# Two expert layers on one core: the down weights of the first one's rounds move from SP's DMA queue to ACT's

### Which function is being tuned?

```python
for e in range(N_EXPERTS):                       # 32
    hidden = jax.nn.silu(t @ w_gate[e]) * (t @ w_up[e])      # w_gate, w_up: 1024 x 256
    y = y + combine[:, e:e + 1] * (hidden @ w_down[e])       # w_down: 256 x 1024
```

### Which lines change?

SP no longer issues the down weights of rounds 1 to 7. ACT does: after `quad_act` of a round it issues the four down halves of the next one, and for round 7 the four quarters in 2 KB rows. It needs no wait of its own: the `yg` copy before it has waited until PE had read the down weights whose places are filled. SP now issues G and U only, and goes from U7 straight to the second block's pieces. Round 0, and the extra rounds that only an overfull expert would need, stay as they were.

```diff
-                for i in range(AHEAD, HALVES):
+                for i in range(AHEAD, 8):
                     sp.wait_ge(used1, i + 1)
                     expert_half(1, i)
...
             first_quads()
-            for i in range(HALVES):
+            for i in range(8):
                 if i >= AHEAD:
                     sp.wait_ge(used1, HALVES + i + 1)
                 expert_half(2, i)
-            with sp.Fori(3, NQ - 1) as q:
-                quad(q, q)
-            last_quad()
+            with sp.Fori(3, NQ) as q:
+                quad(q, q, 8)
...
-            with act.Fori(0, NQ) as q:
+            def down_halves(q):
+
+                for i in range(8, HALVES):
+                    src = w_down[0][q * 4 + i - 8:q * 4 + i - 7] if isinstance(q, int) else w_down[0][bass.ds(q * 4 + (i - 8), 1)]
+                    act.dma_start(half_place(i, q), src.rearrange("a (p k) n -> p (a k n)", p=P)).then_inc(piece1[i], 16)
+
+            def last_down():
+
+                src = w_down[0][4 * (NQ - 1):4 * NQ].rearrange("a (p c) n -> p a c n", p=P)
+                for i in range(8, HALVES):
+                    c, n = (i - 8) // 2, (i - 8) % 2
+                    act.dma_start(half_place(i, NQ - 1).rearrange("p (a n) -> p a n", a=4),
+                                  src[:, :, c, n * 512:(n + 1) * 512]).then_inc(piece1[i], 16)
+
+            quad_act(0)
+            down_halves(1)
+            with act.Fori(1, NQ - 2) as q:
                 quad_act(q)
+                down_halves(q + 1)
+            quad_act(NQ - 2)
+            last_down()
+            quad_act(NQ - 1)
```

More of the change, by code:

```diff
@@ L588, in first_quads, with quad @@
                     expert_half(1, i)
-                for i in range(AHEAD, HALVES):
+                for i in range(AHEAD, 8):
                     sp.wait_ge(used1, i + 1)
                     expert_half(1, i)
-            def quad(q, it):
-                for i in range(HALVES):
+            def quad(q, it, pieces):
+                for i in range(pieces):
                     sp.wait_ge(used1, (it - 1) * HALVES + i + 1)
                     expert_half(q, i, it)
[L598 to L608, removed]
             first_quads()
-            for i in range(HALVES):
+            for i in range(8):
                 if i >= AHEAD:
@@ L623, in _ @@
                     with sp.Fori(0, NQ) as q:
-                        quad(q, r * NQ + q)
+                        quad(q, r * NQ + q, HALVES)
                 sp.wait_ge(more_done1, 1)
```

### Where does the old version spend its time?

The page is one execution under the profiler, slowest core; times in us unless marked ns, Lnnn a source line. Parts: engine busy times, 40 slices in busy tenths (PEclk is TensorE's granted clock), DMA queues, the critical chain, the costliest instruction groups (busy, mean ns, idle before and its releaser), DMA issues.

```text
span 1886.5 us, 21868 instructions
## 1 busy us (share of the span) xinstructions
PE 1740.7 (92%) x9516; PEld 921.3 (49%) x9516; DVE 449.2 (24%) x772; ACT 198.6 (11%) x338; POOL 42.2 (2%) x126
## 2 busy tenths in 40 slices
PE   7888987677999999999999999999999999998778
PEld 5678664343854444548563444444454444432233
DVE  2766532111731000037331100111001001110003
ACT  2342121111121000010210000000000000000001
POOL 5002000000000000000000000000000000000000
PEclk9989999888999999999999999999999999999999
DMA  7031569999664332452459999899999999999991
GB/s 272 3 135 48 207 249 421 422 422 406 248 225 178 134 134 67 173 204 71 168 209 395 384 384 403 320 376 414 414 401 414 412 412 392 405 414 414 413 402 59
DMA packets 136507, 548.23 MB, mean 291 GB/s; under 512 B 7585, under 2 KB 12818, under 8 KB 109282
## 3 DMA queue, kind: packets, MB, share of 16 engines
q1 hardware_dynamic: 133280, 540.67, 72.6%
q0 software_dynamic: 1664, 5.05, 0.7%
q10 hardware_dynamic: 1474, 1.19, 0.2%
HBM read 543.51 MB, written 1.05 MB: 289 GB/s over the span
## 4 chain that ended last, share of the span: by engine, by line
PE 78%; DMA 13%; DVE 4%; ACT 2%; SPq 2%; issue 1%; DVEq 0%; ACTq 0%
PE ps L2028 15%; PE ps L2035 9%; PE ps L2062 7%; DMA ring<-in_w_down 7%; DMA ring<-in_exp_w 6%; PE ps L1724 4%; PE ps L2070 4%; PE ps L1896 4%; PE ps L1872 4%; PE ps L1911 4%; PE ps L1777 3%; PE ps L1663 2%; PE ps L1435 2%; PE ps L1842 1%; PE ps L1810 1%; PE ps L1554 1%
## 5 line engine op out<-in xcount | busy, mean ns | idle before, releaser
L2028 PE MATMUL ps<-ring,xT 128*128 128x512 f32 x672 | 292.8, 594 | 1.5 <-DVE xT L2878 0.8
L2035 PE MATMUL ps<-ring,xT 128*64 128x512 f32 (+3 forms) x1536 | 226.6, 480 | 16.8 <-DMA ring<-in_exp_w 16.8
L2028 PEld LDWEIGHTS ps<-ring,xT 128*128 128x128 f32 x672 | 126.4, 190 | 162.4 <-issue 160.2
L2035 PEld LDWEIGHTS ps<-ring,xT 128*64 128x64 f32 (+1 forms) x1536 | 86.4, 128 | 148.3 <-issue 113.2
L2062 PE MATMUL ps<-ring,work 128*128 128x512 f32 x336 | 150.8, 601 | 3.1 <-DMA ring<-in_exp_w 3.1
L2929 DVE TENSOR_TENSOR work<-work,ps 128x512 f32<-128x512 f32 (+3 forms) x32 | 38.4, 1201 | 461.0 <-PE ps L2028 300.4
L2070 PE MATMUL ps<-ring,work 128*64 128x512 f32 (+1 forms) x672 | 113.6, 524 | 11.5 <-DMA ring<-in_exp_w 11.5
L2062 PEld LDWEIGHTS ps<-ring,work 128*128 128x128 f32 x336 | 62.6, 192 | 79.4 <-issue 79.4
L1191 ACT ACTIVATE work<-ps 128x512 f32<-128x512 f32 (+3 forms) x32 | 21.2, 661 | 632.0 <-PE ps L2035 323.0
L1641 PE MATMUL ps<-ring,work 128*32 128x256 f32 x976 | 64.8, 413 | 22.0 <-DMA ring<-in_w_up 20.9
L1896 PE MATMUL ps<-ring,xT 128*128 128x512 f32 (+1 forms) x192 | 80.6, 574 | 3.6 <-ACT xT L1084 3.6
(11 more groups left out here) (522 smaller groups left out, 1567.4 us busy)
## 6 DMA issues: line engine op xcount, KB each, us to landing
ring<-in_exp_w SPq DMA_DIRECT2D x168, 2048.0 KB, 15.7
ring<-in_w_up SPq DMA_DIRECT2D x32, 1024.0 KB, 18.6
ring<-in_w_down SPq DMA_DIRECT2D x32, 1024.0 KB, 18.5
ring<-in_dense_w SPq DMA_DIRECT2D x15, 2048.0 KB, 8.3
ring<-in_w_gate SPq DMA_DIRECT2D x29, 1024.0 KB, 18.1
ring<-in_w_in SPq DMA_DIRECT2D x6, 2048.0 KB, 14.3
ring<-in_w_in SPq DMA_DIRECT2D x8, 1104.0 KB, 16.4
ring<-in_w_out SPq DMA_DIRECT2D x4, 2048.0 KB, 12.1
```

Of the source, the lines that this page charges most:

```text
L2028: ins = mm(ps[:, bank + b, :], slots_k(m, k), w[:, i, b * 512:(b + 1) * 512], start=start, stop=stop)
L2035: ins = mm(ps[n * j:n * (j + 1), bank, 0:c], slots_k(m, k), columns, start=start, stop=stop, tile_position=(0, n * j))
```

### How long did it take before?

| | |
|---|---|
| median of 3 runs | 1893.38 us (1892.94 to 1893.44) |
| the profiled execution's own time | 1888.26 us |
| its span in the trace | 1886.5 us |
| mean granted PE clock | 0.974 |
| PE busy, share of the span | 92% |
| first experts, first gate matmul to last scatter | 255.8 to 470.0 us |
| DMA queues: q1 (SP), q10 (ACT), q0 (POOL) | 540.67, 1.19, 5.05 MB |

### What did the forecast say?

The DMA engines, full at 422 GB/s in the first experts, were taken as the bound. Terms 0 + 0 + 8.2 (foreign packets beside D7) + 2.0 (clock) = +10.2 us on 1893.4 gave 1903.6 us, range 1894 to 1912.

### Faster or slower?

The kernel needs nearly the same time, 0.38% more.

The changed kernel takes 1901.75 us (median of 7 runs, 1897.04 to 1904.40), the one before 1893.32 us (7 runs, 1892.48 to 1894.96). The medians are 8.4 us apart. The ratio, worked out from all the runs and not from the two medians, is 1.0038, 95% interval 1.0026 to 1.0051: 7.2 us slower, 4.9 to 9.7. Forecast were 1903.6 us, a range of 1894 to 1912, and "slower".

A forecast was written before the change was run, and what follows sets the result against it.

The forecast's parts named there:

- The rounds: First experts: D and U land together, DMA stays full at about 422 GB/s, PE waits 5 to 10 us a round; cost 0.
- D6's end: Round 6 on PE: D6's matmuls end at 439.3 to 444.4 us, before the change at 438.87.
- The share of two queues: DMA engines: two queues are served one packet for one, whatever the size; D7 gets a fifth of the bytes beside U7.
- equal bytes: Rival for U7 and D7: queues share bytes equally, both land at 464; +9.8 us, the same 1903; chance 0.10.
- dearer small packets: Rival: small packets of two queues cost more than those of one, adding 7.2 us; 1908 to 1913, chance 0.15.
- The term of 8.2 us: Last round: 96 of D7's packets per engine alternate with strangers, packets of the mixer's first weights, costing 8.2 us.
- The two waits of 5 us: End of the last round: PE waits some 5 us before each of D7's last two quarters.
- First issued, first served: Rival: ACT's transfers hardly overtake or get overtaken, D7 lands as before plus 1 us; 1892 to 1897, chance 0.15.
- ACT: 0: ACT's issue of the down weights: four issues end before the silu is wanted and cost nothing on the path.
- the 1 us of copy: On ACT the issues come after the `yg` copy, so D starts 1 us later than SP would issue it.
- The clock: After the waits, D7's last quarter and the scatter run at a lowered clock: 2.0 us, bounds 0 and 4.8.
- The sum: Whole kernel: 0 + 0 + 8.2 + 2.0 = +10.2 us, 1903.6 us on the median, 0.54% slower.

The follow-up runs named there:

- e1: The changed kernel with only round 7's four down quarters (D7) issued by SP behind U7 as before: 1894.53 us, ratio 1.0013.
- e2: The kernel before with only D7's four quarters issued on ACT's queue: 1899.71 us, ratio 1.0036.
- e4: The kernel before with only D7 on ACT's queue, as four ordinary halves in 8 KB rows read by PE in one piece: 1903.69 us, ratio 1.0051.
- e7: The changed kernel run again as it is, for a second trace: 1901.38 us, ratio 1.0043.
- e3: The changed kernel with the second block's first weights held back until D7's third quarter has landed: 1896.40 us, ratio 1.0013.
- e6b: The kernel before with D7's quarters on ACT, plus 1 and 7 idle matmuls before PE's waits for the last two quarters: 1903.60 us, ratio 1.0049.
- e6: The kernel before with D7's quarters on ACT, plus 2 and 15 idle matmuls before PE's waits for the last two quarters: 1908.78 us, ratio 1.0082.

### Why was the prediction right, point by point?

**The rounds: right in the main.** D and U share the queues, the DMA engines lose nothing (422 GB/s in the slices, 421 in e1), and by e1 the rounds cost little beside a late end. But PE waited 9.6 us for D1 and then for U 13.3, 1.7, 5.7 and 9.8 us, where I had said 5 to 10 in each round, and D was not always read at once behind U: 3.6 and 1.0 us more went to waits for it.

**D6's end: a little low.** I said 439.3 to 444.4 us. Counted from before's first gate matmul it is 445.9 in the first trace and 443.3 in the second. The first one has both U6 and D6 at a low clock, 6.09 and 5.32 us, and I had allowed for one.

**The share of two queues: right as a rule.** One packet for one, shown at sizes 8 and 2, 2 and 2, 8 and 8 KB. The equal bytes I gave a chance of 0.10 to are ruled out by e2 and e4, dearer small packets by e2 and e7.

**The term of 8.2 us: right for e2, too large here.** It took 96 foreign packets per engine. In e2, with D6 on time, there are 95, and the quarter is 8.3 us late. In the changed kernel the late D6 also delays G7's read, hence SP's issue of the strangers: 22 and 57 on average met D7, and the last quarter was 3.4 and 6.9 us late. The sentence "each microsecond by which it starts later than that costs the sum little" was wrong in its reason: a late D6 takes strangers away. The wait that keeps them out gives back 4.7 us of 7.2. e3, with no strangers at all, is still 2.5 us over before (0.8 to 4.4), and the sum had nothing for that. Its one trace does not show where: it is 0.9 us longer between the marks and 0.9 shorter behind them. Whether D6's lateness is the cause stays open.

**The two waits of 5 us: wrong already in the working.** 32 packets at 170 ns put D7's quarters 5.4 us apart, at 461.5, 466.9 and 472.3. PE, ready at 466, would then have waited 0.9 us and some 4.5. In e2 it waited 0.66 and 4.24 us, in the changed kernel only 2.35 before the last quarter, in its second trace 1.96 and 4.36.

**First issued, first served: out.** D7's packets and the mixer's alternate once both are there. ACT is held for 6.56 to 12.99 us by D7's issues, and SP's issues of the mixer's weights come within 0.1 us of G7's read all the same (453.85 for 453.79 in e2). What no term had: from an issue to its first packet, with nothing ahead of it in its own queue, 3.6 us pass in e2 for D7 (442.98 to 446.59).

**ACT: 0 was right, the 1 us of copy was not.** The four issues are not behind the `yg` copy but beside it; on ACT, in the changed kernel:

```profile
450.56 1.02 ACT L1057 ACTIVATE work<-ps 128x1024 f32<-128x1024 f32 x1 [7.21 <-PE ps L1670]
450.57 6.56 ACTq L1070 DMA_DIRECT2D ring<-in_w_down  x4
457.96 0.38 ACT L1052 ACTIVATE work<-ps 128x256 f32<-128x256 f32 x1 [6.37 <-PE ps L1639]
```

The hold of 6.56 us (12.99 in e2) ends before the silu is wanted at 465.03, as I had it. An activation behind the issues does wait for them, though: in e2 the next one starts at 456.03, behind a hold that ends at 455.97, and PE did not need it sooner.

**The clock: right in kind, 2.0 us said, 0.4 to 0.9 measured on the path.** In e2 and the changed kernel's two traces the last quarter and the scatter together run 2.5 to 3.2 us slower, but the step overlooked the idle time behind the scatter, which takes the scatter's part up.

**The sum.** 0 + 8.2 + 2.0 = 10.2 was forecast; the phase grew by 3.8 us (3.4 + 0.4) in the first trace and 7.8 (6.9 + 0.9) in the second, and the times by 7.2 and 8.1. Both terms were too large by less than the range held. That 1903.6 lies 1.9 us from the median is in part luck: two terms too large, and against them 2.5 us in e3 for which the sum had no term. The two traces differ in when the queues meet, so the phase differs from execution to execution. It can't be read from the spread of the times, though, as I had argued for e7: with more runs the kernel before spread as far, 1888.5 to 1895.5 us in one set of 29 and from 1885.8 in another. The 5 us at the front of the program (first gate matmul at 256 or at 260 us) are a part of that.

None of the kernels tried is faster than the one before. By the earlier trace rows there is little for one of this kind to win: the one queue keeps the DMA engines full up to a last quarter with 1.1 us of matmul behind it.

### What carries over to other kernels?

Where the DMA engines were full, the second queue moved no more bytes in sum (421 GB/s for 422); it only decided who was served next, packet for packet, so the transfer in smaller rows got the smaller share of the bytes. Equal rows were no cure: e4 lost 9.7 us. A single queue in the order of use acts as a priority, and here it was worth most at the end of a DMA-bound stretch, where prefetches for later work must not run beside what PE waits for. If a second queue is wanted, hold the prefetches back until the last needed piece but one has landed: one wait gave back 4.7 us of 7.2 here.

### What did the runs show of the hardware that I had not expected?

A DMA issue on ACT starts 0.01 us after the activation ahead of it has started (450.56 and 450.57; 0.14 us in e2) and does not wait for its end. Two queues lose next to no rate against one: 1.53 MB of 2 KB packets in 4 us against 1.56, 421 GB/s in the rounds against 422. The 16 DMA engines did not end a transfer together: with a second queue active, the last of D7's packets trailed over some 4 us in the first trace. And in both kernels with added matmuls (8 in e6b, 17 in e6) there is an idle stretch of 1.6 us that nothing in the trace explains, so keeping PE busy was not a clean measure of the clock.
